# RWKV input stage re-sequenced, and the last norm tile centred while it is summed

### What is the reference?

```python
z = (h @ p['ab_w_in'][i]).astype(jnp.float32)
za, zb = z[..., :A_SHIFT_COLS], z[..., A_SHIFT_COLS:]
za_prev = jnp.concatenate([shift_prev.astype(jnp.float32)[:, None, :], za[:, :-1]], axis=1)
zs = za + (za_prev - za) * p['rwkv_mu'][i]
r, k, v, wd, ad, gd = jnp.split(zs, (...), axis=-1)
w_log = -jax.nn.softplus(-(p['rwkv_w0'][i] + jnp.tanh(wd) @ p['rwkv_w2'][i])) - 0.5
decay = jnp.exp(-jnp.exp(w_log))
a = jax.nn.sigmoid(p['rwkv_a0'][i] + ad @ p['rwkv_a2'][i])
gate = jax.nn.sigmoid(gd) @ p['rwkv_g2'][i]
kk = l2_normalize(split_a(k * p['rwkv_k_k'][i]))
k = k * (1.0 + (a - 1.0) * p['rwkv_k_a'][i])
o_a, S_rwkv = rwkv7_recurrence(r_h, split_a(decay), k_h, v_h, kk, a_h, S_rwkv0)
o_a = (group_norm(o_a, ...) + jnp.sum(r_h * k_h * p['rwkv_r_k'][i], -1, keepdims=True) * v_h)

# every sub-layer: h = layer_norm(ALPHA*h + f)
xc = xf - jnp.mean(xf, -1, keepdims=True)
var = jnp.mean(xc * xc, -1, keepdims=True)
return xc * lax.rsqrt(var + LN_EPS) * g + b
```

### Which lines change?

The shift is computed from the current row times (1 - mu), scaled by ScalarE, and the previous row times mu, so VectorE needs no difference tile. Tanh becomes a sigmoid with a rescaling. The projections `lora_a` and `lora_w` change places; `l2` comes a unit earlier, and `gate` two units later, evicted by VectorE. The decay's exponentials take their factor in ScalarE, and the ones at chunk ends are replaced by products with the chunk's last value. Operands are made behind the units 10 to 13 instead of after them. The bonus weight goes into the constant of the product (`a_rkb`), and the bonus sums stand behind the first group of transposes, whose order is now 3, 1, 2, 0. GpSimd works tile by tile (288 columns) where it took 1152. `keep_busy` falls from 11 + 7 to 3 rounds, `keep_warm_hidden` from 72 to 56 products. In the norms, the last tile is centred in the operation that adds the residual; the square of the mean is taken ahead of its copy, and the deviation ahead of the first subtraction. The output leaves in three stores (4, 3 and 1 tiles) instead of two.

```diff
                 jobs.extend((name, tag, j, c, l) for j in range(2) for c in range(2))
 
     norm(0)
-    jobs.extend((k, t) for k in ("lora_w", "lora_a", "gate") for t in range(4))
-    jobs.extend(("l2", t) for t in range(4))
+    jobs.extend((k, t) for k in ("lora_a", "lora_w", "l2", "gate") for t in range(4))
+    jobs.extend(("nat", j, NAT_ORDER[0]) for j in range(3))
     jobs.extend(("bonus", t) for t in range(4))
-    jobs.extend(("nat", j, m) for m in NAT_ORDER for j in range(3))
+    jobs.extend(("nat", j, m) for m in NAT_ORDER[1:] for j in range(3))
     jobs.extend(("gram", j, e, q) for j in range(2) for q in range(2) for e in range(2))
     jobs.extend(("MV", j, c) for j in range(2) for c in range(2))
     invert("a")
...
@@ -396,6 +396,13 @@
                 if mine:
                     eng.wait_ge(bank_free[b], use[b] + mine)
 
+        def centred_tile(eng, n, d):
+
+            if d < DT - 1:
+                eng.wait_ge(sem("early"), (DT - 1) * EARLY[n] + d + 1)
+            else:
+                eng.wait_ge(bank_free[2], TABLE[NORM_STAGE[n]][3][2] + DT // 2)
+
         def wait_count(eng, s, count):
             if not isinstance(count, int) or count > 0:
...
@@ -505,18 +519,19 @@
 
                 if k == 4:
                     pe.wait_ge(sem("const_in"), 64)
-                    pe.wait_ge(sem("lora_act"), 1)
+                    pe.wait_ge(sem("shifted"), 1)
+                    lora("lora_a", slice(64, P), 12, 0)
+                elif k == 5:
+                    pe.wait_ge(sem("lora_w_in"), 1)
                     lora("lora_w", slice(0, 64), 12, 0)
-                elif k == 5:
-                    lora("lora_a", slice(64, P), 12, 0)
                 elif k == 6:
-                    pe.wait_ge(sem("lora_act"), 2)
-                    lora("gate", slice(0, P), 13, 512)
-                elif k == 7:
                     pe.wait_ge(sem("ksq"), 1)
                     for t in range(4):
                         bank = start(("l2", t))
                         fin(pe.matmul(bank[:, 0:T], C("blk"), a_tb[:, t, :], start=True, stop=True), ("l2", t))
+                elif k == 8:
+                    pe.wait_ge(sem("lora_act"), 2)
+                    lora("gate", slice(0, P), 13, 512)
...
@@ -603,18 +618,13 @@
                 fin(mm, ("sS", t))
 
             def between_units():
-                pe.wait_ge(sem("rk"), 1)
-                for t in range(4):
-                    bank = start(("bonus", t))
-                    fin(pe.matmul(bank[:, 0:T], C("blk"), a_rk[:, t, :], start=True, stop=True), ("bonus", t))
                 for mt in NAT_ORDER:
                     if mt == 0:
-                        keep_busy(11)
                         pe.wait_ge(sem("shifted"), 14)
                     elif mt == 3:
                         pe.wait_ge(sem("kk_prev"), 1)
                     elif mt == 1:
-                        keep_busy(7)
+                        keep_busy(3)
                         pe.wait_ge(sem("operands"), 1)
                     else:
                         pe.wait_ge(sem("operands_pool"), 1)
@@ -626,6 +636,12 @@
                                    kr[:, t, 0, tok(j)])[mt]
                             mm = pe.transpose(bank[0:w, t * P:(t + 1) * P], src, C("ident"))
                         fin(mm, ("nat", j, mt))
+                    if mt == NAT_ORDER[0]:
+                        pe.wait_ge(sem("rk"), 1)
+                        for t in range(4):
+                            bank = start(("bonus", t))
+                            fin(pe.matmul(bank[:, 0:T], a_rkb[:, t, :], a_rk[:, t, :], start=True, stop=True),
+                                ("bonus", t))
                 for j in range(2):
...
@@ -924,34 +940,33 @@
                 if k == 0:
                     act.wait_ge(sem("shift_pad"), 1)
                 act.wait_ge(unit_done, u0 + k + 1)
+                nc.scalar.activation(a_z[:, t, :], gemm[j][:, 0:T], ACT.Copy, scale=a_mu1[:, t:t + 1])
                 nc.scalar.activation(a_zp[:, t, 1:1 + SEQ], gemm[j][:, 0:SEQ], ACT.Copy)
                 nc.scalar.activation(a_zp[:, t, 1 + SEQ:ZPW].rearrange("p (b s) -> p b s", s=5)[:, :, 1:5],
                                      gemm[j][:, SEQ:T].rearrange("p (b s) -> p b s", s=DS), ACT.Copy
                                      ).then_inc(bank_free[j], 1)
                 if k == 3:
                     act.wait_ge(sem("shifted"), 2)
-                    nc.scalar.activation(a_z[0:64, 12, :], a_z[0:64, 12, :], ACT.Tanh).then_inc(sem("lora_act"), 1)
+                    nc.scalar.activation(a_z[0:64, 12, :], a_z[0:64, 12, :], ACT.Sigmoid, scale=2.0
+                                         ).then_inc(sem("lora_act"), 1)
                     nc.scalar.activation(a_z[:, 13, :], a_z[:, 13, :], ACT.Sigmoid).then_inc(sem("lora_act"), 1)
-                elif k in (4, 5, 6):
-                    name, dst, bias = (("lora_w", a_ld, "w0"), ("lora_a", a_a, "a0"), ("gate", a_gate, None))[k - 4]
+                elif k in (4, 5):
+                    name, dst, bias = (("lora_a", a_a, "a0"), ("lora_w", a_ld, "w0"))[k - 4]
                     for t in range(4):
                         act.wait_ge(*full((name, t)))
-                        src = jb((name, t), T)
-                        if bias:
-                            nc.scalar.activation(dst[:, t, :], src, ACT.Sigmoid, bias=pc(bias, t)
-                                                 ).then_inc(drained[bank_of((name, t))], 1)
-                        else:
-                            copy((name, t), dst[:, t, :], src)
-                elif k == 9:
+                        nc.scalar.activation(dst[:, t, :], jb((name, t), T), ACT.Sigmoid, bias=pc(bias, t)
+                                             ).then_inc(drained[bank_of((name, t))], 1)
+                elif k == 7:
                     act.wait_ge(*out(("l2", 3)))
                     link(nc.scalar.activation(m(A_TB, 1152), m(A_TB, 1152), ACT.Ln))
+                elif k == 8:
+                    nc.scalar.activation(m(A_TB, 1152), m(A_TB, 1152), ACT.Exp, scale=-0.5).then_inc(sem("knorm"), 1)
+                elif k == 9:
+                    act.wait_ge(sem("cums"), 1)
+                    nc.scalar.activation(m(A_EIN, 1152), m(A_CUM, 1152), ACT.Exp, scale=-EM05).then_inc(sem("ein"), 1)
                 elif k == 10:
-                    nc.scalar.activation(m(A_TB, 1152), m(A_TB, 1152), ACT.Exp, scale=-0.5).then_inc(sem("knorm"), 1)
-                elif k == 11:
-                    act.wait_ge(sem("cums"), 1)
-                    nc.scalar.activation(m(A_EIN, 1152), m(A_CUM, 1152), ACT.Exp).then_inc(sem("ein"), 1)
-                elif k == 12:
-                    nc.scalar.activation(m(A_LD, 1152), m(A_LD, 1152), ACT.Exp).then_inc(sem("eld"), 1)
+                    act.wait_ge(sem("ein"), 1)
+                    nc.scalar.activation(m(A_CUM, 1152), m(A_CUM, 1152), ACT.Exp, scale=EM05).then_inc(sem("ecum"), 1)
 
             env["stage"]("za", rows_in)
...
 
             def between_units():
-                act.wait_ge(sem("ein"), 1)
-                nc.scalar.activation(m(A_CUM, 1152), m(A_CUM, 1152), ACT.Exp, scale=-1.0).then_inc(sem("ecum"), 1)
-                nc.scalar.activation(m(A_EE, 1152), m(A_EE, 1152), ACT.Exp).then_inc(sem("exps"), 1)
-                act.wait_ge(sem("last_rows"), 1)
-                for mt in NAT_ORDER[:3]:
+                for mt in (3, 1, 0):
+                    if mt == 1:
+                        act.wait_ge(sem("last_rows"), 1)
+                        act.wait_ge(sem("shifted"), 14)
                     for j in range(3):
...
+
             def shift(i, j, u0, use):
 
                 k = 4 * i + j
                 t = ZA_ORDER[k]
                 dve.wait_ge(bank_free[j], use[j] + i + 1)
-                d, z = a_dz[:, k % 2, :], a_zp[:, t, :]
-                link(V.tensor_tensor(d[:, 0:ZPW - 1], z[:, 0:ZPW - 1], z[:, 1:ZPW], ALU.subtract))
-                V.scalar_tensor_tensor(out=a_z[:, t, 0:SEQ], in0=d[:, 0:SEQ], scalar=pc("mu", t), in1=z[:, 1:1 + SEQ],
+                z = a_zp[:, t, :]
+                V.scalar_tensor_tensor(out=a_z[:, t, 0:SEQ], in0=z[:, 0:SEQ], scalar=pc("mu", t), in1=a_z[:, t, 0:SEQ],
                                        op0=ALU.mult, op1=ALU.add)
-                V.scalar_tensor_tensor(out=a_z[:, t, SEQ:T].rearrange("p (b s) -> p b s", s=DS),
-                                       in0=d[:, 1 + SEQ:ZPW].rearrange("p (b s) -> p b s", s=5)[:, :, 0:4],
-                                       scalar=pc("mu", t),
-                                       in1=z[:, 1 + SEQ:ZPW].rearrange("p (b s) -> p b s", s=5)[:, :, 1:5],
-                                       op0=ALU.mult, op1=ALU.add).then_inc(sem("shifted"), 1)
-                if k == 5:
+                zs = a_z[:, t, SEQ:T].rearrange("p (b s) -> p b s", s=DS)
+                V.scalar_tensor_tensor(out=zs, in0=z[:, 1 + SEQ:ZPW].rearrange("p (b s) -> p b s", s=5)[:, :, 0:4],
```

(160 more changed lines are left out.)

### Where does the old version spend its time?

One profiled execution on the slowest core, in us unless ns is written; L12 is line 12 of the kernel. 1 busy time (PEld: TensorE's weight loads), 2 busy tenths in 40 slices (PEclk: granted clock), 3 DMA queues, 4 the chain that ended last, 5 costly groups with the idle time before them and its releaser, 6 DMA issues.

```text
span 1473.4 us, 30676 instructions
## 1 busy us (share of the span) xinstructions
PE 1409.7 (96%) x12120; PEld 1341.9 (91%) x12120; DVE 902.7 (61%) x1204; ACT 648.0 (44%) x983; POOL 455.2 (31%) x464
## 2 busy tenths in 40 slices
PE   7999999887999999999999999999998899999996
PEld 7999999877979799999999999998987769999996
DVE  4444456976564465654577775568777466655544
ACT  4333336534234354333453443377683345333333
POOL 3333032632324122215211127431016651211343
PEclk9999999999998999999999999999998999999999
DMA  7555543311224155555445555434334015555541
GB/s 284 170 159 185 162 152 100 103 32 31 92 87 151 65 193 159 169 165 177 147 140 159 162 176 177 142 95 143 118 120 146 31 72 186 157 159 168 181 158 52
DMA packets 50623, 203.39 MB, mean 138 GB/s; under 512 B 5697, under 2 KB 5697, under 8 KB 49761
## 3 DMA queue, kind: packets, MB, share of 16 engines
q1 hardware_dynamic: 46224, 181.03, 38.6%
q0 software_dynamic: 4016, 19.81, 3.7%
q10 hardware_dynamic: 288, 1.18, 0.2%
HBM read 192.17 MB, written 9.83 MB: 137 GB/s over the span
## 4 chain that ended last, share of the span: by engine, by line
PE 84%; DVE 8%; ACT 4%; issue 3%; POOL 1%; DMA 0%; ACTq 0%; POOLq 0%; DVEq 0%
PE gemm L2634 23%; PE gemm L2638 23%; PE gemm L2635 23%; DVE wlo L2571 2%; ACT whi L2566 2%; PE gemm L2670 1%; PE job L1763 1%; PE job L876 1%; PE job L1702 0%; PE job L551 0%; PE job L2643 0%; PE job L1670 0%; POOL xsum L3177 0%; PE job L894 0%; DVE M L2296 0%
## 5 line engine op out<-in xcount | busy, mean ns | idle before, releaser
L2634 PE MATMUL gemm<-xhi,whi 128*128 128x290 f32 (+1 forms) x2032 | 615.4, 303 | 18.2 <-DVE wlo L2571 16.2
L2571 DVE TENSOR_TENSOR wlo<-raw,whi 128x1024 fp32r<-128x1024 f32 (+1 forms) x319 | 437.5, 1372 | 305.9 <-ACT whi L2566 303.4
L2566 ACT ACTIVATE whi<-raw 128x1024 fp32r<-128x1024 f32 (+1 forms) x319 | 358.4, 1123 | 599.3 <-PE gemm L2638 595.7
L2638 PE MATMUL gemm<-xlo,whi 128*128 128x290 f32 (+1 forms) x2032 | 606.9, 299 | 1.8 <-DVE xlo L407 1.5
L2635 PE MATMUL gemm<-xhi,wlo 128*128 128x290 f32 (+1 forms) x2032 | 604.0, 297 | 0.0
L2634 PEld LDWEIGHTS gemm<-xhi,whi 128*128 128x128 f32 x2032 | 386.6, 190 | 32.4 <-DVE wlo L2571 19.0
L2638 PEld LDWEIGHTS gemm<-xlo,whi 128*128 128x128 f32 x2032 | 385.8, 190 | 3.3 <-DVE xlo L407 2.0
L2635 PEld LDWEIGHTS gemm<-xhi,wlo 128*128 128x128 f32 x2032 | 386.6, 190 | 1.7
L2634 PE MATMUL gemm<-hhi,whi 128*128 128x288 f32 x704 | 209.6, 298 | 2.6 <-POOL hlo L3193 1.9
L2635 PE MATMUL gemm<-hhi,wlo 128*128 128x288 f32 x704 | 209.6, 298 | 0.0
L2638 PE MATMUL gemm<-hlo,whi 128*128 128x288 f32 x704 | 209.2, 297 | 0.0
(11 more groups left out here) (449 smaller groups left out, 1505.6 us busy)
## 6 DMA issues: line engine op xcount, KB each, us to landing
raw<-in_w_dram SPq DMA_DIRECT2D x255, 512.0 KB, 3.5
raw<-in_w_dram SPq DMA_DIRECT2D x64, 704.0 KB, 4.1
M<-in_ret_in_dram POOLq DMA_DIRECT2D x1, 2048.0 KB, 10.6
out_ret_s_dram<-M POOLq DMA_DIRECT2D x1, 2048.0 KB, 9.2
s_space<-in_gdn_in_dram POOLq DMA_DIRECT2D x4, 512.0 KB, 5.2
M<-in_gdn_in_dram POOLq DMA_DIRECT2D x4, 512.0 KB, 5.7
out_gdn_s_dram<-s_space POOLq DMA_DIRECT2D x4, 512.0 KB, 4.2
out_gdn_s_dram<-M POOLq DMA_DIRECT2D x4, 512.0 KB, 6.7
```

What stands on the lines that cost most here:

```text
L2566: nc.scalar.activation(whi[c % SPL][:, 0:w], raw[c % RAW][:, 0:w], ACT.Copy).then_inc(hi_ready, 1)
L2571: nc.vector.tensor_tensor(wlo[c % SPL][:, 0:w], raw[c % RAW][:, 0:w], whi[c % SPL][:, 0:w].bitcast(F32), ALU.subtract).then_inc(lo_ready, 1)
L2634: pe.matmul(bank[:, 0:w_], whi[s][:, w], hi[:, f0 + q, 0:w_], start=first, stop=False)
L2638: mm = pe.matmul(bank[:, 0:w_], whi[s][:, w], lo[:, f0 + q, 0:w_], start=False, stop=last)
```

### How fast was the old version?

| | us |
|---|---|
| median of 3 runs (1468.86 to 1469.93) | 1469.47 |
| the profiled execution's own time | 1475.2 |
| its span | 1473.4 |
| TensorE matmul busy | 1409.7 (96%) |
| VectorE busy | 902.7 (61%) |
| ScalarE busy | 648.0 (44%) |
| GpSimd busy | 455.2 (31%) |
| TensorE idle ahead of a product of a unit, ended by `wlo` | 16.9, 12 times, longest 8.3 |
| one low part `wlo` of 128x1024, undisturbed | 1.23 |
| one difference tile (L1131), undisturbed | 0.46 |
| 48 transposes of `nat` (L627), 268.5 to 313.1 us | 5.8 |
| one operation that adds the residual (L3021) or centres a tile (L2990) | 0.46 |

### What happened to the run time?

About level: a run takes 0.36% less time than it did.

The changed kernel takes 1463.3 us (median of 20 runs, of which 19 lie between 1459.77 and 1468.99; one disturbed run is left out of the ratio), the kernel before 1468.96 us in 20 runs beside it. The ratio is 0.9964 with a 95% interval of 0.9953 to 0.9975: 5.3 us faster, between 3.7 and 6.9 us. Forecast were 13.5 us and a time of 1450 to 1462 us. The profiled execution took 1460.42 us with a mean granted clock of 0.993; the one of before took 1475.2 us at 0.986. The 14.8 us between these two executions are therefore not the effect of the change.

The account below looks back on a forecast made before the run. TensorE was taken to bound nearly the whole program, VectorE the stretch before the first gram product. Gram, norm 3 and centring summed as 1469.5 - 11.6 - 1.3 - 0.6 = 1456 us, range 1450 to 1462.

Parts of the forecast that it names:

- What bounds the stretch: From the eighth RWKV input unit to the first gram product, VectorE works without pause; TensorE waits or does throw-away products.
- 11 to 12 us from the gram: RWKV input stage: units end near 290, first gram product near 301.5 instead of 313.1; all saved on the path.
- VectorE's net saving of about 8 us: Input stage: differences (5.6 us), two subtractions and the scaling pass dropped, four gate evictions (near 1.6 us) added.
- perhaps 3 us more in stretched operations: Input stage: VectorE held up less, with GpSimd working in quarters and its bonus weights gone; perhaps 3 us.
- 5.6 us of difference tiles: Seven VectorE differences dropped between the eighth input unit and the first gram product, at their held-up average of 0.81 us.
- work that TensorE cannot avoid: After its input units, ahead of the gram: the bonus sums and 48 transposes, about 8 us.
- The end of the units: RWKV input units placed to end near 290; before, input units and bonus sums were through at 295.2.
- the other side: Input stage: more GpSimd collisions, delayed key products, gram no earlier, fewer fillers costing clock; about 1473 us, slower 0.02.
- Norm 0: 56 warm products instead of 72 end 2.1 us sooner; about 1 us counts, included in the gram's place.
- Norm 3: Fewer warm products there behave as at norm 0: 1 to 2 us saved.
- Centring while summed: Early norms: one 0.45 us operation off each, partly given back by the deviation before the first subtraction; 0.5 to 1 us.

### Why the forecast had the direction right and the size wrong

**The main cause of the gain.** The kernel is 5.3 us faster (ratio 0.9964, 0.9953 to 0.9975) because VectorE, which works nearly without a pause from the weights of unit 11 (of 0 to 13) of the RWKV input stage to its last operand ahead of the first gram product, has less to do there and is held up less by GpSimd. That operand is ready 79.2 us after the last residual add of norm 0 instead of 87.2, 8.0 us sooner, and the first gram product follows after 83.8 us instead of 90.1, 6.3 us sooner. With only VectorE's difference tiles put back, the operand was ready after 82.1 us, the gram came after 86.6, and the time was 0.9992 (0.9979 to 1.0005) of the kernel before. With only GpSimd's multiplication by the bonus weight put back, it was 80.2 and 86.3 us and 0.9978 (0.9961 to 0.9996). So 2.9 + 1.0 of the 8.0 us are shown by runs. The rest is read from the two traces, and no run separates it: among it are the two subtractions that are gone (2.8 us) and the bonus evictions, which now follow that operand (1.5), less the gate evictions (1.6). The norms give about 1.0 us at norm 3 and 0.4 at norm 5 in the trace, but the norm part by itself measured 1.0012 (0.9986 to 1.0037), with slower transposes ahead of the gram in its profile (4.5 instead of 2.8 us).

**What bounds the stretch.** That VectorE bounds it and TensorE waits or does throw-away products was right. In the changed kernel and its five variants the last transposes start 0.5 us behind VectorE's last operand, wherever that lies (74.3 to 82.1 us), and the gram follows 4.0 to 4.1 us after their start, or 5.5 to 5.7 where TensorE's clock is down. When 3 us of VectorE's work were moved from before unit 13's weights to after them, TensorE's 4.2 us wait shrank to 1.2, another of 4.1 us arose directly ahead of these transposes, and the gram came 1.4 us later, not sooner: the operand was ready at the same time (79.0 us), and the transposes were slower.

**The step that failed: 11 to 12 us from the gram.** The forecast took VectorE's net saving of about 8 us, added "perhaps 3 us more in stretched operations", and put all of it on the path, with the gram near 301.5 us. It was 6.3 us. In its own terms, the traces give 7.4 + 0.6 - 1.7.
- *The hold-ups by GpSimd: 3 us forecast, 0.6 measured.* VectorE writes the low part of each unit's weights ahead of the unit. Between that of unit 11 and the last operand, what VectorE's operations took beyond their plain lengths fell from 7.7 to 4.7 us. But 2.4 of these 3.0 us are one difference tile that took 2.90 us instead of 0.46, and the forecast had them already in the 5.6 us of difference tiles that it dropped. With GpSimd's last three products cut to 8 columns the gram came after 78.8 us, 4.9 us sooner, as VectorE's operations returned to their plain lengths (0.48 for 1.02 us, 1.35 for 2.01 us and so on): so much was still held up. Working in quarters saved nothing: with GpSimd over 1152 columns at once the distance was 83.9 us, the same, as one VectorE operation then waited 2.4 us and one 0.9, where in quarters six wait 0.5 to 0.7 us. In the profiles the operations that lengthen have two inputs in the on-chip buffer, or are copies within it; the four gate evictions from the accumulator banks kept their 0.45 us with GpSimd busy beside them. The Trainium skill, page "SBUF — State Buffer", section "Who interferes with whom", states the rule: a VectorE instruction with two SBUF inputs contends with a GpSimd instruction that reads SBUF, one in a two-port mode contends with GpSimd too, and whichever issues first has the shared ports for its whole instruction. The run with whole arrays agrees: the VectorE operation of 0.48 us that was issued beside GpSimd's product of 3.64 us ended 0.3 us after it.
- *What stands behind the last operand: nothing forecast, 1.7 us lost.* The sum had the bonus sums and the transposes as work that TensorE cannot avoid, but no term for the new order. Before, 24 transposes followed VectorE's last operand, and the gram came 2.9 us after it; now 36 do, and they start only behind the first bonus eviction (in three variants the profile puts their wait down to it), so it is 4.6 us.
- *Work on VectorE is not all on the path: 8 us forecast, 7.4 measured.* The first nine of the fourteen difference tiles lie where TensorE mostly sets the pace and cost 0.5 us by the run with the tiles put back; the last five cost 2.4. Up to unit 11 hardly anything was gained: it starts 57.1 us after that residual add before and 56.7 us after (280.07 - 223.00, 281.47 - 224.81). The bonus evictions behind the last operand, which the forecast did not list, made up for most of this.
- *The end of the units.* It was placed near 290, which is 67 us after that residual add, against 70.1 before. The operand work that used to stand behind the units stands between them and delays the weights' low parts, so that the last unit ends 4.2 us later and not sooner, and what follows is 9.5 instead of 20.0 us.

**The clock, which the forecast had only on the other side.** It named lost clock as a way to a slower kernel and put no price on it in the sum. Behind its 4.21 us wait TensorE had a granted clock of 0.66 for 5 us (a mean over its two levels, 1.2 and 2.4 GHz: its products came 0.24 us apart at first and 0.13 later), and the unit took 4.8 us instead of 3.3. By the trace this loss was hardly on the path: VectorE went on meanwhile and was kept waiting 0.16 us, and the last transposes start as far behind its last operand, 0.5 us, as in the variants where TensorE had waited for it. No run takes the slow unit away alone. Where such a wait lay directly ahead of the transposes, the loss counted in full: 1.7 us with VectorE's work moved behind unit 13's weights, 1.5 us with the bonus weight put back.

**Norm 0.** Forecast was about 1 us; from the last residual add to the low part of the third unit's weights it is 15.9 us instead of 16.4 (240.66 - 224.81, 239.36 - 223.00), so 0.5 us. The warm products take 2.1 us less and end 2.5 us sooner after that add, but the low parts of the operand now set the pace. These 0.5 us are part of the 6.3.

**Norm 3.** Forecast 1 to 2 us. From the last residual add of norm 3 to the second unit that follows, the trace has 16.7 us instead of 17.8, about 1.0 us. Right, at the lower edge.

**Centring while summed.** One operation of 0.45 us is off the chain, and the deviation ahead of the first subtraction gives most of it back, as forecast: the reciprocal starts 4.28 us after the last residual add at norm 0 instead of 4.43, and 4.15 instead of 4.35 at norm 5. At these norms that is 0.1 to 0.2 us each, so below the 0.5 to 1 us forecast in all, with another 0.2 us at the end of norm 5 from the smaller last store.

**What stays open.** The trace adds up to 6.3 + 1.0 + 0.4 = 7.7 us less, while the times say 3.7 to 6.9. The stretch with norm 2, between the same two operations of ScalarE in the chain, is 0.2 us longer (746.76 - 662.61 against 756.03 - 672.12), which is not enough. Runs of one kernel differ by up to 9 us with their clock (1459.8 us at 0.993, 1469.0 at 0.986). The mean granted clock of the runs on record was 0.989 for the changed kernel (19 runs), and 0.990 and 0.991 for the kernel before (25 and 18 runs on two chips); 0.001 of it goes with 1.1 to 1.4 us from run to run. An estimate from these numbers, a straight line through each kernel's runs read at 0.990, gives 1462.5 against 1469.1 us, 6.6 us apart. So a lower clock can account for 1 to 2 us of the gap. Why the changed kernel gets it, from its fewer throw-away products or from its waits, was not separated.

### What carries over to other kernels?

Before summing up what a busy engine saves, find the unit from which it sets the pace, and count only the operations from there to its last operand; then count what the other engine still has to do behind that operand. Plain lengths and hold-ups go into the sum apart, or a held-up operation that is dropped is counted twice. An engine that holds another one up is part of that one's price: here taking its operations away paid and cutting them into pieces did not. Work moved from behind a stage into it can bring its end forward and still hold up the feed of the busiest engine, and a wait of some 4 us there cost its clock as well, which counts where no slower engine hides it.

### What did the runs show of the hardware that was not expected?

A wait of TensorE of 4.1 to 4.6 us was followed by slow products in all four profiles that had one in this stretch. After 4.21 us unit 13 took 4.8 instead of 3.3 us; after 4.11 us the last 36 transposes took 5.79, and after 4.27 us 5.58, instead of 4.12; after 4.55 us unit 13 took 5.2 us, at a granted clock of 0.62 from 295 to 300 us. A wait of about 2.1 us ahead of the same 24 transposes had no effect in one profile (2.84 us, clock 1.00) and cost 1.6 us in another (4.47 us, clock 0.64 to 0.73), both with 14 throw-away products just before it. Ahead of unit 13 a wait of 2.26 us (GpSimd over 1152 columns) was followed by a unit of 4.8 us, and one of 2.53 us (bonus weight put back) by one of 3.3. After waits of 2.0 us and less none was seen in this stretch. The lower level lasted for some of these products only, and the loss is 1.5 to 1.9 us each time. So a change that shortens the work ahead of such a wait can lose its gain to the clock, or not, from one profile to the next.
